# Last layer's experts: down product behind the unit's own gate products

**Profiler page.** The page is one execution under the profiler, slowest core; times in us unless marked ns, Lnnn a source line. Parts: engine busy times, 40 slices in busy tenths (PEclk is TensorE's granted clock), DMA queues, the critical chain, the costliest instruction groups (busy, mean ns, idle before and its releaser), DMA issues. The chain is left out here.

```text
span 2670.8 us, 50310 instructions
## 1 busy us (share of the span) xinstructions
PE 2332.5 (87%) x20452; PEld 1579.5 (59%) x20452; DVE 1251.3 (47%) x2768; ACT 716.5 (27%) x1694; POOL 381.5 (14%) x402
## 2 busy tenths in 40 slices
PE   6999989879979997898888679999879988797885
PEld 3444455459954444465565568877658877654444
DVE  3877764668842114532121563344668842521113
ACT  2101065445431002022222120034434430221120
POOL 0000000113340001132221000000213320221120
PEclk9999999989999997999999889999979999798998
DMA  8455301200015101699997733222300033699886
GB/s 370 194 242 225 126 32 50 80 33 5 4 59 242 71 1 65 235 387 371 362 366 297 290 136 126 95 73 91 105 25 4 5 124 126 253 413 381 349 337 240
DMA packets 78262, 466.74 MB, mean 175 GB/s; under 512 B 17104, under 2 KB 29008, under 8 KB 49616
## 3 DMA queue, kind: packets, MB, share of 16 engines
q1 hardware_dynamic: 53584, 413.14, 39.3%
q0 software_dynamic: 24448, 50.38, 5.0%
HBM read 440.12 MB, written 61.08 MB: 188 GB/s over the span
## 5 line engine op out<-in xcount | busy, mean ns | idle before, releaser
L2682 PE MATMUL xp_psG<-moe_ring,rt_xt 128*64 128x256 f32 (+1 forms) x2048 | 326.7, 403 | 16.8 <-DMA moe_ring<-in_moe 16.4
L2682 PEld LDWEIGHTS xp_psG<-moe_ring,rt_xt 128*64 128x64 f32 (+1 forms) x2048 | 226.2, 163 | 95.2 <-issue 34.8
L523 PE MATMUL win_ps<-h,win_ring 128*128 128x512 f32 x512 | 225.9, 600 | 5.4 <-PEq L293 5.4
L583 DVE SCALAR_TENSOR_TENSOR mod_acc<-ada_ring,cv_silu,mod_acc 128x512 f32<-128x512 f32 x280 | 197.9, 748 | 10.8 <-issue 0.4
L523 PEld LDWEIGHTS win_ps<-h,win_ring 128*128 128x128 f32 x512 | 96.8, 192 | 125.3 <-issue 125.3
L2703 PE MATMUL xp_psY<-moe_ring,rt_aT 128*64 128x512 f32 (+1 forms) x512 | 162.2, 603 | 7.6 <-DVE rt_aT L2955 7.6
L2563 POOL DMA_INDIRECT y_rows<-rt_y,rt_dst x84 | 84.3, 1003 | 486.0 <-DVE rt_y L2960 279.7
L2948 DVE TENSOR_TENSOR rt_sg<-rt_sg,xp_psG 128x128 f32<-128x128 f32 x84 | 24.1, 287 | 273.2 <-ACT rt_sg L2754 273.2
L2667 PEld LDWEIGHTS xp_psT<-cst,rt_xg 128*128 128x128 f32 x672 | 79.0, 147 | 117.3 <-DMA rt_xg<-h_rows,rt_tok 86.4
L2050 PE MATMUL sc_ps<-sc_NT,sc_XI 64*64 64x64 f32 x2560 | 146.8, 220 | 0.5 <-issue 0.4
L2667 PE MATMUL xp_psT<-cst,rt_xg 128*128 128x128 f32 x672 | 96.5, 290 | 57.9 <-DMA rt_xg<-h_rows,rt_tok 57.9
(11 more groups left out here) (524 smaller groups left out, 4366.5 us busy)
## 6 DMA issues: line engine op xcount, KB each, us to landing
moe_ring<-in_moe SPq DMA_DIRECT2D x128, 1536.0 KB
ada_ring<-in_ada SPq DMA_DIRECT2D x22, 2048.0 KB, 15.0
win_ring<-in_win SPq DMA_DIRECT2D x20, 2048.0 KB, 8.0
cb_yg<-y_rows SPq DMA_DIRECT2D x16, 1024.0 KB, 11.8
mg_ring<-in_mg SPq DMA_DIRECT2D x16, 768.0 KB, 4.3
mg_wo<-in_wo SPq DMA_DIRECT2D x2, 4096.0 KB, 14.2
pr<-y_rows SPq DMA_DIRECT2D x8, 1024.0 KB, 18.6
ml_gate_ring<-in_mg SPq DMA_DIRECT2D x12, 512.0 KB, 3.5
```

The costliest lines, as they stand in the source:

```text
L523: last = pe.matmul(ps[:, n % NB, first(n):T], ring[:, j % 2, c, m * P:(m + 1) * P], h[:, c, first(n):T], start=c == 0, stop=c == KD - 1)
L583: last = dve.scalar_tensor_tensor(out=acc[:, a % 2, s], in0=aring[:, a % 3, c], scalar=weight, in1=acc[:, a % 2, s], op0=ALU.mult, op1=ALU ...
L2682: last = pe.matmul(psG[at:at + m, u % 2, 0:2 * P].rearrange("p (q n) -> p q n", q=2), xt[:, u % 2, c, at:at + m], ring[:, slot, c:2 * KD:K ...
```

**Starting point.**

- median of 3 runs: 2674.06 us (2672.52 to 2676.27)
- the profiled execution's own time: 2672.59 us
- its span in the trace: 2670.8 us
- TensorE matmul busy: 2332.5 us (87%), mean granted clock 0.939
- VectorE, ScalarE, GpSimd busy: 1251.3 (47%), 716.5 (27%), 381.5 us (14%)
- routed experts of the last layer: 2327.5 us (first row transposes) to 2635.6 us (last scatter landed)

**Task.**

```python
scores = jax.nn.sigmoid((hs @ w_router).astype(jnp.float32))       # 64 experts, 8 picked per token
...
hg = jnp.einsum('td,edf->tef', hs, w_gate)                         # D_MODEL 1024 -> D_EXPERT 128
hu = jnp.einsum('td,edf->tef', hs, w_up)
routed = jnp.einsum('tef,efd->td', jax.nn.silu(hg) * hu * gates[:, :, None], w_down)
shared = (jax.nn.silu(hs @ s_gate) * (hs @ s_up)) @ s_down
return routed + shared
```

**Patch.** For the last layer alone (`NEAR`) the static orders of TensorE, ScalarE and VectorE change. TensorE: gate products of u, row transposes of u+2, flip of u, down product of u. ScalarE: sigmoid of u, token copies of u+2, rows out of u. VectorE: activation of u, (a step of the next pass's lists), flipped copy of u, rows out of u. The orders of GpSimd and SyncE, the buffers and the waits of each step stay, and so do the instructions.

```diff
         NEXT_PE = 16
+        NEAR = l == DEPTH - 1
 
@@ tensor
                     for u in range(NU):
-                        if u:
+                        if u and not NEAR:
                             flip(u - 1)
                         gate_up(u)
-                        if u:
+                        if u and not NEAR:
                             down(u - 1)
                         if u == NEXT_PE:
...
                             turn(u + 2)
                         if u == NEXT_PE:
                             list_products(pe, *psNext, next_ps.sem)
-                    flip(NU - 1)
-                    down(NU - 1)
+                        if NEAR:
+                            flip(u)
+                            down(u)
+                    if not NEAR:
+                        flip(NU - 1)
+                        down(NU - 1)
 
@@ scalar
                     for u in range(NU):
                         sigmoid(u)
-                        if u:
+                        if u and not NEAR:
                             rows_out(u - 1)
                         if u + 2 < NU:
                             tokens_out(u + 2)
-                    rows_out(NU - 1)
+                        if NEAR:
+                            rows_out(u)
+                    if not NEAR:
+                        rows_out(NU - 1)
 
@@ vector
                     for u in range(NU):
-                        if u:
+                        if u and not NEAR:
                             flipped_out(u - 1)
                         activate(u)
-                        if u:
+                        if u and not NEAR:
                             rows_out(u - 1)
                         if u >= NEXT_AT:
                             next_lists(u - NEXT_AT)
                         if u == NEXT_PE:
                             dve.wait_ge(next_ps.sem, r + 1)
                             targets(nxt, *psNext).then_inc(next_out.sem, 1)
-                    flipped_out(NU - 1)
-                    rows_out(NU - 1)
+                        if NEAR:
+                            flipped_out(u)
+                            rows_out(u)
+                    if not NEAR:
+                        flipped_out(NU - 1)
+                        rows_out(NU - 1)
```

**Estimate beforehand.** The prediction took the stretch as bound by its transfers; about 2.4 us earlier rows and slots, -0.5 us at the end and little over +2 us, half likely, in the last units netted about -2 us: 2672 us, range 2657 to 2682.

**After the run.** The edit hardly moved the run time (+0.23%).

The changed kernel takes 2678.39 us (median of 16 runs, 2674.18 to 2687.88) against 2673.01 us (16 runs, 2669.03 to 2682.91) of the kernel before: a ratio of 1.0023, 95% interval 1.0012 to 1.0034. It is slower by 5 to 6 us. The time lies inside the range that was forecast, but the forecast's sum was -2 us, and the change costs 5 us or more. The profiled execution spans 2673.4 us. It starts the loop over the units 2.8 us earlier than the profile of before and its span is 2.6 us longer, so in this pair of profiles the loop carries the difference. Single executions differ in more than the change: in the seven profiles of this case the loop starts between 2319.1 and 2332.1 us, and the work ahead of it is the same in all.

A forecast was written before the change was run, and what follows sets the result against it.

The forecast's parts named there:

- the forecast's sum: Whole stretch: gain where weights set the pace, gain at the last flip and loss in the last units, net about -2 us.
- the forecast of no change: Whole kernel: no change beyond the bound, 2672 us; chances faster 0.33, same 0.43, slower 0.24.
- the term for the last units: Last four or so units, at TensorE's pace: lose 4 x 1.3 = 5 us, little over +2 us left after weight wait, half likely.
- the -0.5 us that the sum gave to the end: End of the loop: the last flip no longer queues behind the down product of the unit before, about -0.5 us.
- The gain of 2.4 us that was set against it: Where weights set the pace: output rows and weight slots come some 2.4 us earlier, once, as a pipeline shift.
- The size of the exposed chain: Sigmoid, activation, flip, copy: of 2.71 us, row transposes fill 1.04; about 1.3 us exposed per unit where TensorE is the limit.
- The way to the other side: Last eight units and first: exposed 1.3 us delays slot releases, last weights land some 8 us later, 2682 us; slower 0.24.
- the middle keeps its rate: Middle of the stretch: rate unchanged, since bytes, buffers and the copies' wait for scatters (135.4 us in all) stay.

**Why the forecast of no change was wrong.**

**The main cause** is the last few of the loop's 36 units (0 to 35), where the transfers no longer set TensorE's pace. In the new order a unit's flip and down product stand directly behind its own gate products, so TensorE idles through the chain sigmoid, activation, flip, copy (1.06 and 0.38 us in each of the last two units), where the old order had the next unit's gate products to run. So the last units came every 7.17 us in the changed kernel; with only the last four units put back into the old order they came every 5.58 us. The stretch from the copy of unit 32's rows into their output buffer to the end of the last down product took 18.5 us in the profile of the changed kernel and 14.3 us before, and the measured time rose from 2673.01 to 2678.39 us (ratio 1.0023, 1.0012 to 1.0034). The runs put the loss there: with the last twelve units in the old order the kernel took the time of before (1.0001, 0.9983 to 1.0019; the stretch 14.0 us), and in the same session, with the first twelve units old and the last ones new, it took 2682.90 instead of 2673.61 us (1.0036, 1.0017 to 1.0055; the stretch 18.5 us). With only the last four units in the new order the kernel was slower too (1.0028, 1.0012 to 1.0044), but there the change of order makes a hole of 4.72 us of its own, so that run says less.

**The step that failed** is the term for the last units. The prediction let them run "at TensorE's pace with rows at hand" and charged 1.3 us for each of four, 5 us; a wait of 2.66 us of the last unit for its weights was to take up all but little over 2 us, "half of it likely". That overlap was not there. In the changed kernel no gate product waited for weights, where they had waited 16.4 us in nine waits before: the last load of weights was issued 3.3 us earlier after the start of the loop. So nothing hid the chains. Nor were the rows at hand: copies of rows still waited for scatters at unit 32 in both kernels, and in the changed one TensorE idled 1.92 us ahead of the flip of unit 32 because of such a wait. With the -0.5 us that the sum gave to the end, the last units stood at +0.5 us in it; they measured +4.2 us (18.5 - 14.3).

That the stretch took 14.3 us both before and with the last four units old is in part luck. Before, the gate products of unit 34 had begun 2.37 us ahead of the copy of unit 32, and those of unit 35 then waited 2.66 us for their weights; with the last four or twelve units old they began 0.40 or 0.15 us behind it, and nothing waited for weights. What the three share, and the changed kernel lacks, is that the next gate products cover the chain.

**The gain of 2.4 us that was set against it was there and got lost.** The sum let rows and slots come earlier once, by a shift of the pipeline. They did: the last load of weights was issued 276.7 us after the start of the loop instead of 280.0, and the copy of unit 28's rows came at 254.7 instead of 261.2 us. But the copy of unit 32 came at 290.5 instead of 289.6 us. Over the seven profiles the copy of unit 28 came at 254.7 to 259.9 us where that unit ran in the new order and at 260.6 to 262.8 us where it ran in the old one; the copy of unit 32 came at 289.3 to 295.9 and 289.6 to 296.6 us. The scatter that it waited for was issued 9.3 us earlier in the changed kernel than before (2580.98 against 2590.24 us) and was out only 1.9 us earlier. In the changed kernel the copies of units 29 to 32, which all waited for scatters, came 8.9 to 9.3 us apart, slower than the 7.17 us that TensorE needed, so the early rows only queued. Between 2546 and 2590 us the weights took 88.6% of the DMA engines' time instead of 76.2%, the rows 11.6 and 11.8%. Whether the scatter stood behind these weights or behind the scatters ahead of it was not tried apart. The Trainium skill, in "DMA: Bandwidth & Descriptors", section "Queues, rings and completion order", says that a DMA engine takes turns between the queues that have work for it; the shares agree with that as far as the rows kept theirs while the weights took the idle time, but no run here tells the order of packets.

**The size of the exposed chain came out right only on average.** The prediction had some 1.3 us per unit, worked out with row transposes behind the gate products. In the traces a unit with them loses 0.7 us (7.17 us instead of 6.45 to 6.50, where nothing else waits), and one without them, as the last two, 1.59 us (7.17 instead of 5.58). It also does not add up over the loop. With VectorE's steps for the lists of the next pass taken out of the chain, units in the front ran at 7.17 instead of 7.71 us, and the kernel stayed as slow (1.0028, 1.0015 to 1.0040); with the first twelve units in the old order it stayed slow too (1.0036, 1.0017 to 1.0055). What the front lost or won did not show in the time.

**The way to the other side that the prediction named was not the one taken.** It let the exposed chain delay the slot releases, so that the last weights would land some 8 us later and the kernel take 2682 us. The time came near that, but the last load of weights was issued 3.3 us earlier, and no gate product waited for any.

**That the middle keeps its rate was right.** Between 2450 and 2530 us the DMA engines were busy at 0.90 in both kernels, and the copies waited 138.1 us for scatters in all, 135.4 us before.

**What stays open.** With four old units at the end the kernel still stood at 1.0011 (0.9997 to 1.0025), with twelve at 1.0001 (0.9983 to 1.0019). Whether units 24 to 31 carry a part of the loss can't be told from these. Nor was the lead of one gate product tried apart from the order of the copies: the old order at the end brings both back. And the profiles alone don't show that the 4.2 us reach the time. The copy of unit 32 came 289 to 297 us after the start of the loop in single profiled executions, and the loop took 310.3 and 308.3 us in those with the last four and the last twelve units old, close to the 309.0 us of the changed kernel, although their median times are lower. The link to the time rests on the runs. The stretch behind the copy of unit 32 took 14.0 to 14.3 us in all three kernels that end in the old order, and 18.5 us in all three that run in the new one from unit 12 or earlier to the end. Counted from the copy of unit 31, all four kernels with new last units took 26.9 to 27.4 us and the three with old ones 19.3 to 23.2 us.

**What to carry to other kernels.**

Before an in-order engine's program is reordered, go to the last units of the stage and ask what the engine will still wait for there. Idle time that the new order puts between an engine's steps cost nothing here while the engine waited for transfers anyway, and was paid in the last units, where that wait had gone. Do not count on a wait of the old kernel to hide it: the change itself may remove that wait, as it did here with the 2.66 us for the last weights. Earlier release of one buffer helps only as far as the next resource lets it; here the early slots fed the weights, and the rows came no earlier at the end. A new order can be kept out of the last units; here that brought the time back to that of before (1.0001 with the last twelve units old) and no further.

**What was not expected of the hardware.**

A scatter that shares the DMA engines took over ten times as long to land as one that was alone. The last scatter of the changed kernel, with no other scatter and no weights under way, was issued at 2635.28 us and had landed at 2637.99 us, 2.7 us later; that of unit 28, beside the weights and behind other scatters, took 34.2 us (2580.98 to 2615.22, where the copy that waited for it began). Which of the two made the difference was not tried apart. From its timeline:

```profile
2635.28 0.97 POOL L2564 DMA_INDIRECT y_rows<-rt_y,rt_dst  x1 [6.19 <-DVE rt_y L2968]
2637.99 0.18 DVE L3003 COPY rt_dst<-rt_nxt 128x36 uint32<-128x36 uint32 x1 [3.55 <-DMA y_rows<-rt_y,rt_dst]
```

And one idle stretch of TensorE can cost more than itself: in the kernel with only the last four units in the new order, TensorE waited 4.72 us up to 2611.92 us. The granted clock was 0.66 on average in the window from 2610 to 2620 us, a mix of its two levels, and 1.00 in the windows of 10 us before and behind, the upper level of 2.4 GHz. The two next products took 3.68 and 4.45 us instead of 1.94 and 3.62, some 2.6 us more.
